# A hybrid decoder block on eight cores: T sums and stores moved to the fifth chunk, w_ada issued by ScalarE, one convolution tap on ScalarE

**Profiler page.** The page is one execution under the profiler, slowest core; times in us unless marked ns, Lnnn a source line. Parts: engine busy times, 40 slices in busy tenths (PEclk is TensorE's granted clock), DMA queues, the critical chain, the costliest instruction groups (busy, mean ns, idle before and its releaser), DMA issues.

```text
span 2282.0 us, 42858 instructions; the slowest of 8 cores (2275.0 to 2282.0 us)
## 1 busy us (share of the span) xinstructions
PE 2203.7 (97%) x13324; PEld 1276.7 (56%) x13324; DVE 1489.3 (65%) x2098; ACT 1054.1 (46%) x1871; POOL 823.4 (36%) x905
## 2 busy tenths in 40 slices
PE   4989999999998999999999999999999999999998
PEld 3545555555554888886666666644444444444443
DVE  4654256776777788887666666687666675565564
ACT  2552254656563433344444455478877871111111
POOL 0011197747532577764111111200000123444443
PEclk9999999999999999999999999999999999999999
DMA  9978546568867568648555554656656556444442
GB/s 260 257 230 239 152 153 188 141 163 220 217 157 196 175 153 155 144 150 266 178 178 167 171 185 153 210 192 171 159 132 166 172 176 214 177 167 184 167 165 111
DMA packets 127588, 411.59 MB, mean 180 GB/s; under 512 B 11268, under 2 KB 61572, under 8 KB 107400
## 3 DMA queue, kind: packets, MB, share of 16 engines
q1 hardware_dynamic: 104472, 315.51, 42.5%
q0 software_dynamic: 21168, 90.19, 17.9%
q10 hardware_dynamic: 1728, 3.15, 0.4%
HBM read 311.29 MB, written 154.14 MB: 204 GB/s over the span
## 4 chain that ended last, share of the span: by engine, by line
PE 87%; DMA 6%; DVE 3%; issue 2%; ACT 1%; POOL 1%; SPq 0%; DVEq 0%; ACTq 0%; POOLq 0%
PE ps L515 19%; PE ps L614 16%; PE ps L640 16%; PE ps L380 13%; PE ps L253 6%; PE ps L532 5%; PE ps L573 4%; DMA big<-x 3%; PE ps L539 2%; PE ps L447 1%; DMA big<-wmix 1%; DMA big<-hTd 1%; PE ps L406 1%; PE ps L421 1%; PE ps L586 1%
## 5 line engine op out<-in xcount | busy, mean ns | idle before, releaser
L515 PE MATMUL ps<-big 128*128 128x256 bf16 x4144 | 463.4, 273 | 6.5 <-DVE big L1157 4.5
L515 PEld LDWEIGHTS ps<-big 128*128 128x128 bf16 x4144 | 403.0, 98 | 66.7 <-issue 13.7
L614 PE MATMUL ps<-big 128*128 128x512 bf16 x1792 | 388.4, 379 | 3.7 <-DVE big L1610 1.5
L640 PE MATMUL ps<-big 128*128 128x512 bf16 x1792 | 387.4, 379 | 2.7 <-ACT big L730 1.6
L380 PE MATMUL ps<-big 128*128 128x512 bf16 x1536 | 361.4, 380 | 0.0
L614 PEld LDWEIGHTS ps<-big 128*128 128x128 bf16 x1792 | 174.6, 98 | 216.4 <-issue 7.7
L640 PEld LDWEIGHTS ps<-big 128*128 128x128 bf16 x1792 | 175.1, 98 | 214.8 <-issue 4.1
L380 PEld LDWEIGHTS ps<-big 128*128 128x128 bf16 x1536 | 143.3, 98 | 145.0 <-issue 3.5
L2036 POOL TENSOR_TENSOR big<-big 128x512 bf16<-128x512 f32 x64 | 85.1, 1330 | 348.9 <-DVE big L1215 348.6
L1355 DVE TENSOR_TENSOR big<-ps,big 128x384 f32<-128x384 f32 (+1 forms) x192 | 121.2, 632 | 135.3 <-PE ps L408 135.1
L253 PE MATMUL ps<-big 128*128 128x512 bf16 x768 | 174.3, 384 | 11.7 <-DVE big L1315 6.7
(11 more groups left out here) (187 smaller groups left out, 3264.0 us busy)
## 6 DMA issues: line engine op xcount, KB each, us to landing
big<-x SPq DMA_DIRECT2D x64, 512.0 KB, 7.4
fd<-big SPq DMA_DIRECT2D x128, 256.0 KB, 3.0
big<-fd SPq DMA_DIRECT2D x32, 1024.0 KB, 8.1
big<-wsd SPq DMA_DIRECT2D x34, 896.0 KB, 8.0
big<-hsd SPq DMA_DIRECT2D x14, 1792.0 KB, 11.7
big<-w_ada SPq DMA_DIRECT2D x24, 1024.0 KB, 9.2
wsd<-big POOLq DMA_DIRECT2D x20, 1024.0 KB, 10.4
x1s<-big SPq DMA_DIRECT2D x32, 512.0 KB, 4.0
```

The costliest lines, as they stand in the source:

```text
L515: mm = E.matmul(self.psf(b)[:, s * 256:(s + 1) * 256], lhsT=self.ws[tiles[s]][:, wi, k, :], rhs=h[:, hi, k, :], start=first and s == 0 and ...
L614: mm = E.matmul(self.psf(b), lhsT=self.w1t[q][:, wi, k, c * 128:(c + 1) * 128], rhs=h[hi][:, k, :], start=first and k == 0, stop=k == 3, s ...
L640: mm = E.matmul(self.psf(b), lhsT=rows[:, j, :], rhs=self.w2t[q][:, c, wi, :], start=first and j == 0, stop=j == 15, skip_group_check=True)
```

**Timings so far.**

| | before |
|---|---|
| median of 3 runs (lowest to highest) | 2284.35 us (2284.04 to 2284.85) |
| the profiled execution's own time | 2283.59 us |
| its span on the slowest core | 2282.0 us |
| TensorE busy | 2203.7 us, 97% |
| VectorE, ScalarE, GpSimd busy | 1489.3, 1054.1, 823.4 us |
| q1 (SyncE's and ScalarE's transfers), share of 16 engines' span | 42.5% |
| q0 (GpSimd's transfers) | 17.9% |
| x rows' transfers in the chain that ended last | 3% |

**Computes.**

```python
mod = (c_act @ w_ada[l] + b_ada[l])[:, None, :]   # (B,1,6D), c_act = silu(c)
shift1, scale1, gate1, shift2, scale2, gate2 = jnp.split(mod, N_MOD, axis=-1)
h = rmsnorm(x, g_norm_mix[l]) * (1.0 + scale1) + shift1
proj = h @ w_in[l]                                # q, k, v, cb, cc, cx, g_a, g_b
# attention: 12 heads of 128, three groups with (window, dilation) = (128,1), (512,4), (2048,16)
u = causal_short_conv(cc * cx, conv_w[l])         # three taps per channel
y_conv = (cb * u) @ w_branch_conv[l]
merged = jax.nn.sigmoid(g_a + ba) * y_attn + jax.nn.sigmoid(g_b + bb) * y_conv
x = x + gate1 * (merged @ w_out[l])
h2 = rmsnorm(x, g_norm_mlp[l]) * (1.0 + scale2) + shift2
x = x + gate2 * (jnp.square(jax.nn.relu(h2 @ w_mlp_in[l])) @ w_mlp_out[l])
return rmsnorm(x, g_norm_final)                   # S = 4096, D = 1024, DFF = 4096
```

**Modification.** The T sums of chunk 0 are made in round 4, those of chunks 1 and 2 in round 5, and so on (`T_SUMS`), and their stores follow; SyncE issues all x rows first, then the copy of the first chunk to `hTd`. The third group's value weights `wv[2]` are issued one step later. The w_ada loads of the start are issued by ScalarE, and x rows 4 to 7 wait for the sixth of the eight. The first tap of the first chunk's convolution is computed on ScalarE in place of GpSimd.

```diff
--- before.py
+++ after.py
@@ -22,6 +22,7 @@
 ROWB = 415 * 512
 LEAD = 18
 PAIRS = tuple((2 * q, 2) for q in range(8))
+T_SUMS = ((), (), (), (), (0,), (1, 2), (3, 4), (5, 6), (7,))
 NQ = 42
 PLAIN = ((1, 2), (0, 3))
 ORDER = ((2, 0, 1, 3), (3, 0, 1, 2))
@@ -647,6 +648,10 @@
         sem, free = self.sem, self.free
 
 
+        for cg in range(4):
+            for h in range(2):
+                E.dma_start(out=self.wst[cg][:, 4 * h:4 * h + 4, :], in_=self.io['w_ada'][cg][:, 4 * h:4 * h + 4, :]
+                            ).then_inc(sem('wst%d' % (2 * cg + h)), 16)
         E.wait_ge(sem('small'), 80)
         E.activation(out=self.c_sig, in_=self.c_sb, func=AF.Sigmoid).then_inc(sem('cact'), 1)
         for i in range(4):
@@ -893,6 +898,8 @@
 
     def act_conv(self, E, t, n):
         c, m = divmod(n, 3)
+        if m == 1:
+            self.act_tap0(E, c)
         if m:
             return
         b = self.wait_full(E, ('cc', t, c))
@@ -906,6 +913,15 @@
 
 
         self.wait_free(E, ('o', t, ('P3', 'P4')[n // 2], n % 2))
+
+    def act_tap0(self, E, c):
+
+        E.wait_ge(self.sem('head'), c + 1)
+        self.wait_free(E, ('cx', 0, c))
+        if c >= 2:
+            self.wait_free(E, ('cb', 0, c - 2))
+        E.activation(out=self.ub[c % 2], in_=self.z[:, 0:512], func=AF.Copy,
+                     scale=self.convw[:, c * 3:c * 3 + 1]).then_inc(self.sem('tap0'), 1)
 
     def act_square(self, E, t, n):
         i = (n + 2) % 4
@@ -1007,8 +1023,8 @@
                     self.dve_var(E, i)
                 if u % 2 == 1:
                     self.dve_v(E, c, u)
-                    if c < 8 and u < 8:
-                        self.dve_t_sum(E, c, u // 2)
+                if u < 4 * len(T_SUMS[c]):
+                    self.dve_t_sum(E, T_SUMS[c][u // 4], u % 4)
                 if self.early_sum(self.v_group(c, u), u):
                     self.dve_wsum(E, *self.early_sum(self.v_group(c, u), u))
                 if 2 <= u <= 5 and c < 6:
@@ -1709,13 +1725,13 @@
         for c in range(9):
             for q in range(len(self.v_units(c)) // 4):
                 self.pool_v(E, c, 4 * q)
+                if c == 2 and q == 0:
+                    E.dma_start(out=self.wv[2], in_=io['wv'][2]).then_inc(sem('wv2'), 16)
                 g = self.v_group(c, 4 * q)
                 if g in EARLY_LOAD:
                     self.pool_wload(E, EARLY_LOAD.index(g))
                 if self.early_sum(g, 0):
                     self.pool_wstore(E, self.early_sum(g, 0)[0])
-            if c == 1:
-                E.dma_start(out=self.wv[2], in_=io['wv'][2]).then_inc(sem('wv2'), 16)
             if c == 4:
                 self.pool_wq(E, 0)
                 self.pool_wq(E, 1)
@@ -2008,7 +2024,7 @@
 
     def pool_conv(self, E, c):
         sem = self.sem
-        z, u, cr = self.z, self.ub[c % 2], self.carry[c]
+        z, cr = self.z, self.carry[c]
         if c == 0:
             self.wait_full(E, ('qk', 11, 15))
         else:
@@ -2016,11 +2032,6 @@
             E.wait_ge(sem('tap0'), c)
         E.memset(z[:, 0:2], 0.0).then_inc(sem('head'), 1)
         self.wait_free(E, ('cx', 0, c))
-        if c >= 2:
-            self.wait_free(E, ('cb', 0, c - 2))
-        E.wait_ge(sem('head'), c + 1)
-        E.tensor_scalar(out=u, in0=z[:, 0:512], scalar1=self.convw[:, c * 3:c * 3 + 1], scalar2=0.0, op0=ALU.mult,
-                        op1=ALU.add).then_inc(sem('tap0'), 1)
         E.tensor_copy(out=cr, in_=z[:, 512:514]).then_inc(sem('carry'), 1)
 
     def pool_gate(self, E, t, f):
@@ -2047,27 +2058,22 @@
             E.dma_start(out=out, in_=io[name]).then_inc(sem('small'), 16)
         for i in range(4):
             self.sp_row(E, i)
-        for cg in range(4):
-            for h in range(2):
-                E.dma_start(out=self.wst[cg][:, 4 * h:4 * h + 4, :], in_=io['w_ada'][cg][:, 4 * h:4 * h + 4, :]
-                            ).then_inc(sem('wst%d' % (2 * cg + h)), 16)
         for i in range(4, 8):
+            E.wait_ge(sem('wst5'), 16)
             self.sp_row(E, i)
-        for c in range(9):
-            if c < 6:
-                for i in range(4):
-                    self.sp_row(E, 4 * (c + 2) + i)
-            if c == 1:
-                for kp in range(4):
-                    self.wait_free(E, ('xT', 0, kp))
-                E.dma_start(out=io['hTd'], in_=self.h_chunk(0)).then_inc(sem('hTd'), 16)
-            if c:
-                E.wait_ge(sem('tsum'), 4 * c)
-                E.dma_start(out=io['hsd'][c - 1][:, 3:7], in_=self.tst[(c - 1) % 2]).then_inc(sem('tst%d' % ((c - 1) % 2)), 16)
-        self.wait_full(E, ('xT', 7, 3))
-        self.sp_adst(E, 0)
-        self.sp_brow(E, 0)
-        self.sp_brow(E, 1)
+        for i in range(8, 32):
+            self.sp_row(E, i)
+        for kp in range(4):
+            self.wait_free(E, ('xT', 0, kp))
+        E.dma_start(out=io['hTd'], in_=self.h_chunk(0)).then_inc(sem('hTd'), 16)
+        for c in range(8):
+            if c == 7:
+                self.wait_full(E, ('xT', 7, 3))
+                self.sp_adst(E, 0)
+                self.sp_brow(E, 0)
+                self.sp_brow(E, 1)
+            E.wait_ge(sem('tsum'), 4 * c + 4)
+            E.dma_start(out=io['hsd'][c][:, 3:7], in_=self.tst[c % 2]).then_inc(sem('tst%d' % (c % 2)), 16)
 
 
         self.sp_vt(E, 0)
```

**Estimate beforehand.** The prediction took TensorE to pace the kernel after the first 240 us, where transfers hold it up twice; 2284.35 - 3 - 6 = 2275.3 us, range 2269 to 2281.

**Effect.** Run time stayed within half a per cent, up by 0.47%.

The changed kernel is slower: a median of 2295.18 us (2292.25 to 2335.75, 6 runs) against 2284.19 us of the kernel before on the same chips (2282.49 to 2285.24, 6 runs), a ratio of 1.0047, 95% interval 1.0033 to 1.0061, or +10.7 us.

What follows compares the result with a forecast made beforehand.

Steps and rivals of the forecast that it cites:

- I count 3 us of the 5.9: Start, before any value product: of VectorE's 5.9 us waiting for w_ada transfers, 3 us would be gained.
- if the first rows also land late: Bad case at the start: late first x rows on top of saturated stores, 2286 us; slower was given 0.07.
- I count 6 of the 6.7 us: Around 110 to 130 us: x rows land in time, so 6 us of TensorE's 6.7 us idle is gained.
- I charge nothing: After the fifth chunk: the returning stores cost nothing; TensorE waits for none, value buffers run eight groups deep.
- that hold: TensorE's idle of 6.7 us around 110 to 130 us, laid to late x rows and ScalarE's late evictions.
- strongest way to the other side: After 150 us: stores saturate DMA, VectorE's evictions hold TensorE, early gain lost, 2284 us; within 0.2% was given 0.17.
- the 9 forecast: Whole kernel: the forecast gain in us, 3 at the start and 6 around 110 to 130 us.
- I count zero: First chunk's convolution: the tap on ScalarE, replacing one of 0.69 us on GpSimd, changes the time by zero.
- What is won early should reach the end: After the first 240 us TensorE sets the pace, 97% busy over the span, so early gains carry through.

**Why the prediction was wrong.**

The prediction was 2275.3 us, faster; measured were 2295.2 us, slower by 10.7 us (ratio 1.0047). The main cause of the measured outcome: w_ada, issued by ScalarE at once, is moved at the same time as the small constants and the first x rows, which had been ahead of it on one queue and are now late; TensorE's first value product starts at 72.4 us in place of 50.1, and with only this undone the kernel took 2278.35 us, 6.9 us less than before in place of 10.7 more.

- **"The first four rows now share bandwidth with w_ada, so VectorE starts its sums later ... I count 3 us of the 5.9" gained.** This is the step that failed, in sign and by a factor of seven. The start lost 22.3 us in place of gaining 3. The direction of the delay was named, its size never worked out (even the prediction's bad case, "if the first rows also land late", added only 2 us), and the constants on which VectorE's and ScalarE's whole programs begin were not looked at. That the same bytes must land in either kernel did not help: what counted was which landed first. In the changed kernel's trace ScalarE's queue moved 677 packets up to 20.3 us and SyncE's 796, near enough one for one; those of ScalarE's queue, most of them w_ada's 8 KB rows, took 0.785 x 20.3 = 15.9 us of each DMA engine. The last constant landed at 20.27 in place of 5.70 us, 14.57 us later. The x rows then followed at 24.9, 29.5, 34.5 and 44.1 us; in the last, longest gap the wv loads of GpSimd's queue ran as well, with 53.7% of the DMA engines' time from 34.4 to 44 us. VectorE took the rows first by its program, so the sums began at 46.83 in place of 17.96 us, when all of w_ada lay ready. The counts are sums over the stretch and do not show the order of single packets; that the order in time decides is shown by a run: with ScalarE's issues merely put behind the landing of the constants, the kernel took 2281.64 us and its first value product started at 49.6 to 54.4 us. With this move of w_ada alone on the kernel before, it took 20.1 us longer.
- The Trainium skill, in "DMA: Bandwidth & Descriptors", section "Queues, rings and completion order", says that each DMA engine goes round-robin between its queue rows packet by packet. By that rule, the trace agrees: near-equal packet counts, unequal bytes.
- **What could be gained at the start.** VectorE had waited 5.9 us for w_ada before, and the prediction put this down to x rows 4 to 7 on the same queue. With w_ada back on SyncE and these rows held for its sixth piece, VectorE still waited 5.4 us for w_ada at the same step and the first value product started at 49.0 to 51.5 us (before 49.2 to 52.8). Holding those rows back gained nothing that shows, so the premise that they slowed w_ada was wrong.
- **"I count 6 of the 6.7 us" of TensorE's idle time at 110 to 130 us, and "I charge nothing" for the T sums' stores that return later.** The mechanism was right on single cores, the sum wrong on the slowest. (Of the transfers blamed for that hold, the copy of the first chunk had already landed at 85.4 us; the stores and wv's third part were in it.) In the changed kernel the stage of the value products fell from 191.6 to 180.6 us, more than the idle time, and the granted clock of that stretch, 0.95 and 0.88 before, was 1.00. But there the transfers were ahead after 22 us of idle start. With the T sums moved alone, and the start as before, the stage was 182.5 to 191.4 us by core and the kernel's time did not change (ratio 1.0002, interval 0.999 to 1.0014). On a slow core VectorE then waited 13.9 us for the early weight load wmix (4.9 before) and 5.0 us for a store of T sums (none before); TensorE was busy 16.89 of 20 us around 240 us, with the DMA engines at 1.00. The prediction's "strongest way to the other side" had named this: stores after 150 us saturate DMA and VectorE's evictions hold TensorE. With only the way w_ada is issued undone, the kernel gained 6.9 us of the 9 forecast, and part of that by the tap.
- **"The tap on ScalarE ... I count zero."** Wrong, too small: alone it took 3.4 us off (ratio 0.9985). TensorE's waits in that stretch fell from 4.0 to 2.1 us for the last eviction, from 2.5 to 1.8 us for GpSimd's sum and from 1.7 to 0.3 us for ScalarE's first eviction of the mixed products, while its wait for the copy hTd grew from 1.0 to 2.1 us. The tap itself is no shorter on ScalarE (0.72 us against GpSimd's 0.69), so its length is not the reason; what in the engines' order makes the difference is not shown.
- **"What is won early should reach the end".** Held, and so does what is lost. From the first projection product to the end the cores of the kernel before took 2035.5 to 2040.3 us, and seven of the changed kernel's eight 2032.5 to 2035.2, which fits the tap; the eighth, which was the slowest and set the time, took 2040.8 us, with 6.4 us of TensorE's waits for GpSimd's sums where its neighbour core 1 had 2.4. By the median core the start lost 22.1 us, the value stage gained 9.8 and the rest 3.1: 9.2 us slower, near the measured 10.7.

The parts, each alone on the kernel before, give +20.1, +0.5 and -3.4 us, together +17.2; the whole gave +10.7. The 6.5 us between them fit the moved stores paying off once the transfers are ahead: the longest value stage of the eight cores was 189.8 us with the late start alone, 191.4 with the moved sums alone and 182.4 with both, against 191.6 before. But the four intervals together allow some 6 us either way, and the hold of x rows 4 to 7 was never run alone, so this share is argued and not shown. The moved sums and the tap, each alone, gained 2.9 us together, and with the hold of these rows besides 6.9; this difference too is within what the intervals allow. Also left open is why, of eight cores with one program, some keep a value stage of 183 us and others 191 us when T sums are moved; no run varied one core's transfers apart from the others'.

**What to carry to other kernels.**

Putting a large load on a second queue does not only start it sooner: here it took away the order that one queue gave, and the small transfers, once through in 5.70 us, took until 20.27 us. Keep the small loads that open the programs first in time, by a wait if need be, and look at what stands first in each engine's program before judging which transfer matters. A gain read on one core's trace should be checked on all of them, since the slowest sets the time.

**What the runs showed of the hardware.**

Five constants of 4 to 64 KB took until 20.27 us to land when 8 loads of 1 MB were issued on the other queue 1.06 us into the run, and until 5.70 us when these stood behind them on the same queue, or behind a wait on the other (5.86 us). The stretch's bytes hardly differed: 6.95 MB from 3 to 25 us against 6.14 MB.

The Trainium skill, in "DMA: Bandwidth & Descriptors", section "Issuing engines are not separate DMA queues", says that transfers issued by several engines end on the same 16 DMA engines and interleave, and that issuing from several only saves the sequencer's issue time. By that rule, the trace agrees on the interleaving, and its price here was 22 us at the start (50.12 to 72.41 us).
